# Choosing the experts: the ranking ahead of the embeddings' products, and fewer steps to the gather's row numbers

## The chip, the cores and the metric

The kernel runs on one core of a Trainium2 chip. The metric is the device time of one execution in microseconds (us), lower is better. TensorE (PE in the rows; PEld is its loading of weights), VectorE (DVE), ScalarE (ACT) and GpSimd (POOL) compute; SyncE (SP) issues most transfers.

## The reference, cut to what matters

Two layers of a decoder trunk work on 512 rows of 1024 numbers, in float32. Each layer mixes the positions (layer 0 with a gated MLP, layer 1 with sparse attention), normalizes, sends every row through two of 32 experts, normalizes again and adds a gated embedding. The change lies in the choice of experts:

```
def hier_moe(x, wg, bg, we, be, w_in, w_out):
    g_logit = (xt @ wg + bg).astype(jnp.float32)          # 4 groups
    g_sel = jnp.argmax(g_logit, axis=-1)
    p_g = jnp.take_along_axis(g_prob, g_sel[:, None], axis=1)[:, 0]
    e_logit = jnp.take_along_axis(e_logit, g_sel[:, None, None], axis=1)[:, 0]
    top_p, top_i = lax.top_k(jax.nn.softmax(e_logit, axis=-1), TOPK_E)
    top_p = top_p / jnp.sum(top_p, axis=-1, keepdims=True) * p_g[:, None]
    ...
    for g in range(N_EGROUPS):
        h = jnp.einsum('td,edf->tef', xt, w_in_g[g])
        a, b = jnp.split(h, 2, axis=-1)
        h = jax.nn.silu(a) * b * gate[:, g, :, None]
        out = out + jnp.einsum('tef,efd->td', h, w_out_g[g])
x = _layer_norm(ALPHA * x + ffn, ln2_g[i], ln2_b[i])
x = x + (p[i] @ ple_w[i]) * jax.nn.sigmoid(x @ ple_gw[i] + ple_gb[i])
```

## The kernel before

Nothing is scheduled by a planner: each engine has its own hand-written program, and semaphores tie them together. Three stretches of a layer matter here.

**The choice of experts.** When the last router product (PE, L1042) is out, `route` (called from the vector program) runs on VectorE: a long row of small operations in which `link` makes each wait for the one before. It picks two experts for each row and writes the picks as a bf16 matrix `MB` (L1385, semaphore `picks`). TensorE multiplies `MB` with the constants `strict` and `ones` (L1137 to L1140, 14 tiny products, semaphore `ranked`): that gives each row's rank within its expert and each expert's count. VectorE then works out, for each row and pick, a block of 64 rows (`unit`) and a place in it (`slot`), and makes two one-hot matrices, `UVH` and `RSH` (semaphore `coded`). TensorE multiplies these (L1146, the product of the units, semaphore `unit_ps`): the result lists for each block the rows that it gathers. VectorE turns it into `idx_row` and `idx_tok` (L1439 to L1442, semaphore `units_ready`). An expert with more than 64 rows gets further blocks behind the 32 ordinary ones; `meta` holds their experts and their number. The gates (softmax weights) are worked out here too; they are read only after all blocks, in `combine`.

**The embeddings' products.** Meanwhile TensorE does 8 products of the embeddings with `ple_w` (L1151, "pp" jobs, q = 0 to 7, each two matmuls in the source and four in the machine's program), and ScalarE copies each into `PP` (L712). `GATES_AT` and `UNITS_AT` say before which q TensorE does the ranking products and the product of the units; before they are 2 and 6. ScalarE does the exponentials of the gates (L829, L830) at the same q as the ranking.

**The blocks.** GpSimd gathers the rows of a block from `x_rows` in DRAM into `XG` (an indirect DMA, L600), TensorE turns them (L1159), ScalarE copies them to `XGT`, TensorE multiplies with the expert's first weights (L1167, 32 matmuls) and later with its second (L1181). The weights stand in rings of four, `wa` (2 MB each) and `wb` (1 MB each). SyncE loads the first four `wa`, three `wb` and one further pair before and during the choice of experts; the fourth `wb` (L441) waits for the last embedding product. The fifth `wa` (L450) waits until the first block's L1167 products are done, the fifth `wb` (L452) for its L1181. Blocks 4 to 19 come in loops.

Of the kernel before, what the change touches and what calls it, by code (L numbers as in the profile page):

```python
# [9 lines left out]
I32 = mybir.dt.int32  # L10
F32R = mybir.dt.float32r
U32 = mybir.dt.uint32
ALU = mybir.AluOpType
# [3 lines left out]
P = 128  # L17
# [6 lines left out]
T, D = 512, 1024  # L24
NT, KD, BANK = T // P, D // P, 512
# [4 lines left out]
NG, EPG = 4, 8  # L30
NE = NG * EPG
# [4 lines left out]
BLK = 64  # L36
NCH = T // BLK - 1
NOV = 2 * T // BLK - 1
NU = 48
NONE = 4096  # L40
GATES_AT, UNITS_AT = 2, 6
# [86 lines left out]
def trunk(nc, x, p, a_w_in, a_b_in, a_vn_g, a_vn_b, a_w_s, a_b_s, a_w_out,  # L128
# [54 lines left out]
    with ctx:  # L183
        def sb(name, shape, dt=F32):
            return ctx.enter_context(nc.sbuf_tensor(name, shape, dt))
# [14 lines left out]
        def sem(name):  # L200
            return ctx.enter_context(nc.semaphore(name))

        ps = ctx.enter_context(nc.psum_tensor("ps", [P, 8, BANK], F32))
# [7 lines left out]
        C = sb_twin("C", [P, 9216])  # L211
# [31 lines left out]
        def tmp(*dims, area=XT):  # L243
            v = cut(area, at[0], *dims)
            at[0] += int(np.prod(dims))
            return v

        gmax, gkey, gsum, m1, m2, key, dexp, den = (tmp(NT) for _ in range(8))
        geq, gsel, gexp, pen = (tmp(NT, NG) for _ in range(4))
# [5 lines left out]
        rank, base, eidx, blk, slot, unit, further_blk = (tmp(2 * NT) for _ in range(7))  # L255
        ints, inti, intc = (tmp(n).bitcast(I32) for n in (2 * NT, 2 * NT, NE))
# [3 lines left out]
        rowf, offs = tmp(NU, area=C), tmp(NU, area=C)  # L260
# [74 lines left out]
        picks, ranked, coded, unit_ps, units_ready = (sem(n) for n in ("picks", "ranked", "coded", "unit_ps", "units_ready"))  # L335
        xg_zero = sem("xg_zero")
# [72 lines left out]
        def _(sp):  # L409
# [46 lines left out]
            for l in range(DEPTH):  # L456
# [41 lines left out]
                sp.wait_ge(units_ready, l + 1)  # L498
# [28 lines left out]
        def _(pool):  # L527
# [42 lines left out]
            for l in range(DEPTH):  # L570
# [41 lines left out]
                def blocks(it, last):  # L612
                    static = isinstance(it, int)
                    num = (lambda a: a) if static else pool.snap
                    for j in range(RING):
                        first = static and it == 0 and j < 2
                        copies = j - 1 if first else it * (2 * RING) + (j - 2 if last else 2 * j - 2)
                        column = (lambda e: slice(e, e + 1)) if static else (lambda e: bass.ds(e, 1))
                        if not last:

                            copies = copies + (2 if first else 1)
                            pool.wait_ge(xg_used[l], num(it * RING + (j + 1)))
                            pool.sem_inc(passed, 1)
                            g.tensor_copy(stg[:, j:j + 1], idx_tok[:, column(num(it * RING + (RING + j)))]).then_inc(staged[l], 1)  # L624
                            pool.wait_ge(staged[l], num(copies))
                            pool.sem_inc(passed, 1)
                            gather(stg[:, j:j + 1], j, xg_full[j])
                        if not first:
                            store_block(num, column, it * RING + (j - 2), (j - 2) % RING, copies + 1)
# [10 lines left out]

                blocks(0, False)
# [8 lines left out]
                for s in range(RING):  # L650
                    pool.wait_ge(sc_done[s], 16 * NE // RING * (l + 1))
                further = pool.value_load(meta[0:1, NOV:NOV + 1], min_val=0, max_val=NOV)
# [40 lines left out]
        def _(act):  # L693
# [65 lines left out]
            for l in range(DEPTH):  # L759
# [128 lines left out]

                further = act.value_load(meta[0:1, NOV:NOV + 1], min_val=0, max_val=NOV)
# [121 lines left out]
        def _(pe):  # L1011
# [83 lines left out]
            for l in range(DEPTH):  # L1095
# [137 lines left out]

                pe.wait_ge(xg_full[0], 16 * (l * NE // RING + 1))
# [8 lines left out]

                further = pe.value_load(meta[0:1, NOV:NOV + 1], min_val=0, max_val=NOV)
# [112 lines left out]
        def route(dve, v, link, l):  # L1357
# [33 lines left out]
            def spread(row, n):  # L1391
# [3 lines left out]
            link(red(eidx, ew, AX.X, ALU.add))  # L1395
            link(v.memset(one, 1.0))
# [7 lines left out]
            link(red(base, ew, AX.X, ALU.add))  # L1404
            flat = EK.rearrange("p k t e -> p k (t e)")
# [4 lines left out]
            link(ts(inti, ints, 6, None, ALU.logical_shift_right))  # L1410
            link(v.tensor_copy(blk, inti))
# [3 lines left out]
            link(tt(unit, base, blk, ALU.add))  # L1415
            link(v.scalar_tensor_tensor(unit, unit, float(NE - 1), eidx, ALU.add, ALU.subtract))
            link(ts(further_blk, blk, 0.0, None, ALU.is_gt))
            link(tt(unit, unit, further_blk, ALU.mult))
# [4 lines left out]

            link(tt(whose[0:1], cin[0:1].unsqueeze(1).broadcast_to([1, NOV, NE]),
                    iota[0:1, 0:NOV].unsqueeze(2).broadcast_to([1, NOV, NE]), ALU.is_le))
            link(red(owner[0:1], whose[0:1], AX.X, ALU.add))
            link(ts(meta[0:1, 0:NOV], owner[0:1], float(NE - 1), None, ALU.min))
            link(v.tensor_copy(meta[0:1, NOV:NOV + 1], cin[0:1, NE - 1:NE]))
# [7 lines left out]

            dve.wait_ge(unit_ps, l + 1)
            rows, off = rowf[0:BLK], offs[0:BLK]
            link(ts(rows, ps[0:BLK, 2, 0:NU], float(NONE), None, ALU.add))  # L1439
            link(v.tensor_copy(idx_row[:], rows))  # L1440
            link(ts(off, rows, float(T), -float(T), ALU.is_ge, ALU.mult))
            tt(idx_tok[:], rows, off, ALU.add).then_inc(units_ready, 1)  # L1442
# [214 lines left out]
```

## Time and profile before

| | us |
|---|---|
| median of 3 runs | 1179.49 |
| range of the runs | 1179.13 to 1181.81 |
| the profiled execution | 1177.0 |
| its span, first to last instruction | 1175.2 |
| PE busy | 989.0 (84%) |
| DVE busy | 459.0 (39%) |
| chain that ended last: PE, DMA, DVE | 55%, 30%, 7% |

Times in rows are us from the start of the span. Layer 0 chooses its experts from 185 to 206 us and runs its blocks until 472; layer 1 does the same from 806 to 827 and until 1097. A busy PE is not a fast PE: the granted clock stands beside it in the windows.

### The profile page before, as it was taken

What the parts mean: (1) busy time and instruction counts of PE and PEld (TensorE: products, weight loads), DVE (VectorE), ACT (ScalarE), POOL (GpSimd) and SP (SyncE); (2) the same over time, 40 slices, a digit from 0 to 9 for tenths busy, and PEclk for the clock granted to TensorE, in tenths of its full rate; (3) what the DMA queues carried; (4) which work ended last, traced back from release to release, by engine and by line L of the source; (5) the groups of instructions that cost most, each with busy time, mean ns of one, the idle gap of its engine ahead of it and who ended that gap; (6) DMA issues with size and microseconds to landing.
All of it is one profiled execution on the core that took longest, in us unless ns stands there. A gap on an engine that the chain in (4) does not pass through costs nothing.

```text
span 1175.2 us, 14950 instructions
## 1 busy us (share of the span) xinstructions
PE 989.0 (84%) x5700; PEld 661.4 (56%) x5700; DVE 459.0 (39%) x835; ACT 318.9 (27%) x569; POOL 245.5 (21%) x356
## 2 busy tenths in 40 slices
PE   5999998798788888297999989898798778888398
PEld 4887785454444444186868557785454434444176
DVE  3348546021111111774359967546121111111573
ACT  3422313221122212313351355312221211212321
POOL 0002011342223221154100000012242222321135
PEclk9999997898999999598999999897899999989689
DMA  9524119699999999427322200119699999999601
GB/s 345 180 72 173 61 58 421 222 375 392 392 394 392 391 397 389 165 84 247 93 71 72 108 1 1 37 54 383 216 382 384 390 389 397 383 391 387 248 16 57
DMA packets 63718, 282.30 MB, mean 240 GB/s; under 512 B 17072, under 2 KB 20272, under 8 KB 47280
## 3 DMA queue, kind: packets, MB, share of 16 engines
q1 hardware_dynamic: 44896, 253.80, 56.1%
q0 software_dynamic: 11392, 21.00, 5.5%
q10 hardware_dynamic: 7376, 6.76, 1.8%
q8 instruction: 37, 0.61, 0.2%
q14 instruction: 17, 0.14, 0.0%
HBM read 275.23 MB, written 23.07 MB: 254 GB/s over the span
## 4 chain that ended last, share of the span: by engine, by line
PE 55%; DMA 30%; DVE 7%; issue 4%; ACT 2%; POOL 1%; SPq 1%; POOLq 0%; DVEq 0%
DMA wa<-in_e_w_in 28%; PE ps L1056 9%; PE ps L1058 9%; PE ps L1057 9%; PE ps L1167 9%; PE ps L1181 4%; PE ps L1031 3%; PE ps L1159 1%; PE ps L1005 1%; PE ps L1042 1%; PE ps L947 1%; PE ps L972 1%; PE ps L964 1%; PE ps L1151 1%; DMA B<-x_rows,idx_tok 1%
## 5 line engine op out<-in xcount | busy, mean ns | idle before, releaser
L1167 PE MATMUL ps<-wa,XT 128*64 128x256 f32 x1984 | 253.1, 413 | 75.8 <-DMA wa<-in_e_w_in 73.2
L1167 PEld LDWEIGHTS ps<-wa,XT 128*64 128x64 f32 x1984 | 154.1, 149 | 196.0 <-issue 97.5
L1550 DVE TENSOR_TENSOR XT<-XT,ps 128x128 f32<-128x128 f32 x64 | 18.5, 288 | 391.4 <-ACT XT L848 391.4
L1181 PE MATMUL ps<-wb,XT 128*64 128x512 f32 x496 | 119.7, 605 | 0.0
L844 ACT ACTIVATE XT<-ps 128x256 f32<-128x256 f32 x64 | 24.5, 383 | 291.8 <-PE ps L1167 291.8
L560 POOL TENSOR_SCALAR rstd<-mv 128x1 f32<-128x1 f32 x20 | 26.3, 1313 | 363.7 <-DVE mv L1484 363.7
L1058 PE MATMUL ps<-wb_r,XT_r 128*128 128x512 f32 x256 | 101.8, 398 | 0.0
L1031 PE MATMUL ps<-ident,X 128*128 128x128 f32 x192 | 31.5, 319 | 64.6 <-issue 39.3
L1553 DVE COPY B<-ps 64x512 f32<-64x512 f32 x64 | 44.4, 694 | 76.7 <-PE ps L1181 76.7
L1477 DVE TENSOR_TENSOR wa_r<-wa,wb_r 128x1024 fp32r<-128x1024 f32 x56 | 66.0, 1218 | 13.7 <-ACT wb_r L737 13.6
L605 POOL DMA_INDIRECT y_rows<-B,sts x60 | 56.2, 937 | 49.5 <-POOL sts L636 48.3
L1031 PEld LDWEIGHTS ps<-ident,X 128*128 128x128 f32 x192 | 26.4, 165 | 71.0 <-issue 51.6
L854 ACT ACTIVATE B<-ps 64x512 f32<-64x512 f32 x64 | 37.6, 588 | 95.5 <-PE ps L1181 95.5
L600 POOL DMA_INDIRECT B<-x_rows,stg x56 | 53.5, 956 | 45.9 <-POOL stg L624 43.3
L737 ACT ACTIVATE wb_r<-wa 128x1024 fp32r<-128x1024 f32 x56 | 55.7, 1047 | 18.4 <-issue 16.5
L1159 PEld LDWEIGHTS ps<-ident,B 64*128 64x128 f32 x512 | 37.3, 141 | 37.9 <-issue 37.9
L1056 PE MATMUL ps<-wb_r,B_r 128*128 128x512 f32 x128 | 52.8, 413 | 4.7 <-DVE XT_r L1471 4.7
L1159 PE MATMUL ps<-ident,B 64*128 64x64 f32 x512 | 46.1, 232 | 12.4 <-DMA B<-x_rows,idx_tok 12.4
L1181 PEld LDWEIGHTS ps<-wb,XT 128*64 128x64 f32 x496 | 30.2, 136 | 46.6 <-issue 46.6
L1058 PEld LDWEIGHTS ps<-wb_r,XT_r 128*128 128x128 f32 x256 | 49.5, 193 | 10.8
L1056 PE MATMUL ps<-wb_r,C_r 128*128 128x512 f32 x128 | 50.8, 397 | 3.6 <-DVE wa_r L1477 3.6
L1057 PE MATMUL ps<-wa_r,B_r 128*128 128x512 f32 x128 | 51.6, 403 | 0.0
(225 smaller groups left out, 1604.7 us busy)
## 6 DMA issues: line engine op xcount, KB each, us to landing
wa<-in_e_w_in SPq DMA_DIRECT2D x62, 2048.0 KB, 26.8
wb<-in_e_w_out SPq DMA_DIRECT2D x62, 1024.0 KB, 21.4
wa<-in_ple_gw SPq DMA_DIRECT2D x4, 2048.0 KB, 25.1
wa<-y_rows SPq DMA_DIRECT2D x8, 1024.0 KB, 8.0
wa<-in_a_w_in SPq DMA_DIRECT2D x3, 2048.0 KB, 13.8
wa<-in_b_w_in SPq DMA_DIRECT2D x3, 2048.0 KB, 8.7
wa<-in_a_w_out SPq DMA_DIRECT2D x2, 2048.0 KB, 7.9
x_rows<-C ACTq DMA_DIRECT2D x8, 512.0 KB, 2.9
```

The costliest lines, as they stand in the source:

```text
L600: pool.indirect_dma_start(XG[s], None, x_rows, bass.IndirectOffsetOnAxis(ap=col, axis=0), bounds_check=last_tok, oob_is_err=False).then_in ...
L605: pool.indirect_dma_start(y_rows, bass.IndirectOffsetOnAxis(ap=col, axis=0), src, None, bounds_check=last_row, oob_is_err=False).then_inc( ...
L737: s.activation(rounded(high), values, ACT.Copy).then_inc(wgt_high, 1)
L1031: last = nc.tensor.transpose(ps[:, 2 * (n % 2) + h, b * P:(b + 1) * P], src[:, k * P:(k + 1) * P], ident[:])
L1056: mm(bank, left_high, right_high, start=(k == 0), stop=False)
L1057: mm(bank, left_high, right_low, start=False, stop=False)
L1058: last = mm(bank, left_low, right_high, start=False, stop=(k == KD - 1))
L1159: last = nc.tensor.transpose(ps[:, k, b * BLK:(b + 1) * BLK], XG[slot][:, b * P:(b + 1) * P], ident[0:BLK, 0:BLK])
L1167: last = mm(ps[n * BLK:(n + 1) * BLK, 2 + k, 0:FF], XGT[k][:, c, :], tile[:, c, n * FF:(n + 1) * FF], start=(c == 0), stop=(c == KD - 1))
L1181: last = mm(ps[n * BLK:(n + 1) * BLK, 4 + 2 * k + n, :], HT[k][:, c, :], tile[:, c, n * BANK:(n + 1) * BANK], start=(c == 0), stop=(c == 1))
L1477: v.tensor_tensor(rounded(values), values, rounded(high), ALU.subtract).then_inc(wgt_low, 1)
L1553: return v.tensor_copy(YO[slot][:, BANK:], ps[BLK:2 * BLK, 5 + 2 * k, :])
```

## The change

Both constants go down by two: `GATES_AT` from 2 to 0 and `UNITS_AT` from 6 to 4. The 14 ranking products now stand ahead of all embedding products, and the product of the units behind four of them. In `route`, the block number is no longer cut out by a shift and two conversions, but had as rank minus slot, scaled by 1/64 within the next operation; `NE - 1 - eidx` is made before the wait for `ranked` and added to `base` behind it. The whole of "further block or not" is one operation. The row numbers `idx_tok` are made first and straight from PSUM, then `idx_row`; the experts of the further blocks and the gates come behind. The semaphores `rows_coded` and `further_known` guard what now comes later. The gates' numbers have a buffer of their own, `gate_tmp`, since the old place is overwritten by the first blocks.

```diff
-GATES_AT, UNITS_AT = 2, 6
+GATES_AT, UNITS_AT = 0, 4
...
+        gate_tmp = sb("gate_tmp", [P, 3 + NG, NT])
...
-                sp.wait_ge(units_ready, l + 1)
+                sp.wait_ge(further_known, l + 1)
...
+                pool.wait_ge(rows_coded, l + 1)
                 blocks(0, False)
...
+                pe.wait_ge(rows_coded, l + 1)
                 pe.wait_ge(xg_full[0], 16 * (l * NE // RING + 1))
...
+            link(ts(blk, eidx, -1.0, float(NE - 1), ALU.mult, ALU.add))
             link(v.memset(one, 1.0))
             dve.wait_ge(ranked, l + 1)
...
             link(red(base, ew, AX.X, ALU.add))
+            link(tt(base, base, blk, ALU.add))
...
             link(v.tensor_copy(ints, rank))
-            link(ts(inti, ints, 6, None, ALU.logical_shift_right))
-            link(v.tensor_copy(blk, inti))
             link(ts(ints, ints, BLK - 1, None, ALU.bitwise_and))
             link(v.tensor_copy(slot, ints))
 
-            link(tt(unit, base, blk, ALU.add))
-            link(v.scalar_tensor_tensor(unit, unit, float(NE - 1), eidx, ALU.add, ALU.subtract))
-            link(ts(further_blk, blk, 0.0, None, ALU.is_gt))
-            link(tt(unit, unit, further_blk, ALU.mult))
+
+            link(tt(blk, rank, slot, ALU.subtract))
+            link(v.scalar_tensor_tensor(unit, blk, 1.0 / BLK, base, ALU.mult, ALU.add))
+            link(v.scalar_tensor_tensor(unit, rank, float(BLK), unit, ALU.is_ge, ALU.mult))
             link(tt(unit, unit, eidx, ALU.add))
...
+            dve.wait_ge(unit_ps, l + 1)
+            codes, off = ps[0:BLK, 2, 0:NU], offs[0:BLK]
+            link(ts(off, codes, float(T - NONE), -float(T), ALU.is_ge, ALU.mult))
+            v.scalar_tensor_tensor(idx_tok[:], codes, float(NONE), off, ALU.add, ALU.add).then_inc(units_ready, 1)
+            ts(idx_row[:], codes, float(NONE), None, ALU.add).then_inc(rows_coded, 1)
+
             link(red(owner[0:1], whose[0:1], AX.X, ALU.add))
             link(ts(meta[0:1, 0:NOV], owner[0:1], float(NE - 1), None, ALU.min))
-            link(v.tensor_copy(meta[0:1, NOV:NOV + 1], cin[0:1, NE - 1:NE]))
+            dve.sem_inc(further_known, 1)
...
-            dve.wait_ge(unit_ps, l + 1)
-            rows, off = rowf[0:BLK], offs[0:BLK]
-            link(ts(rows, ps[0:BLK, 2, 0:NU], float(NONE), None, ALU.add))
-            link(v.tensor_copy(idx_row[:], rows))
-            link(ts(off, rows, float(T), -float(T), ALU.is_ge, ALU.mult))
-            tt(idx_tok[:], rows, off, ALU.add).then_inc(units_ready, 1)
```

POOL, ACT and PE also wait for `further_known` before they read the number of further blocks, behind the ordinary blocks.

TensorE's program in layer 0, from the turning of the embeddings (L1126) to the turning of the first block's rows (L1159), before:

```order
L1126 MATMUL ps<-ident,C 128x128 x8
L1151 MATMUL ps<-wb,C 128x512 x4
L1138 MATMUL ps<-XT,strict 128x32
...
L1140 MATMUL ps<-XT,ones 128x32 x4
L1151 MATMUL ps<-wb,C 128x512 x8
L1146 MATMUL ps<-C,XT 64x48 x8
L1151 MATMUL ps<-wb,C 128x512 x4
L1159 MATMUL ps<-ident,B 128x64 x8
```

and in the changed program, where L1133 turns the embeddings, L1145 to L1147 rank, L1158 are the embedding products, L1153 the units and L1166 turns the first block:

```order
L1133 MATMUL ps<-ident,C 128x128 x8
L1145 MATMUL ps<-XT,strict 128x32
...
L1147 MATMUL ps<-XT,ones 128x32 x4
L1158 MATMUL ps<-wb,C 128x512 x8
L1153 MATMUL ps<-C,XT 64x48 x8
L1158 MATMUL ps<-wb,C 128x512 x8
L1166 MATMUL ps<-ident,B 128x64 x8
```

The ranking moved ahead of all embedding products. Of these, two more stand behind the units than before, and so between the units and the first block.

VectorE's program from the one-hot matrices on, before (L1420 to L1422 the matrices, L1424 to L1428 the further blocks, L1431 to L1435 the gates, L1439 to L1442 the row numbers):

```order
L1422 TENSOR_TENSOR C<-C,val 128x384
L1424 TENSOR_TENSOR C<-XT,iota 1x480
L1426 TENSOR_REDUCE C<-C 1x15
L1427 TENSOR_SCALAR meta<-C 1x15
L1428 CAST meta<-XT 1x1
L1431 TENSOR_REDUCE XT<-XT 128x4
...
L1435 TENSOR_TENSOR gates<-gates,XT 128x4
L1439 TENSOR_SCALAR C<-ps 64x48
L1440 CAST idx_row<-C 64x48
L1441 TENSOR_SCALAR C<-C 64x48
L1442 TENSOR_TENSOR idx_tok<-C 64x48
```

and in the changed program:

```order
L1431 TENSOR_TENSOR C<-C,val 128x384
L1432 TENSOR_TENSOR C<-XT,iota 1x480
L1434 CAST meta<-XT 1x1
L1438 TENSOR_SCALAR C<-ps 64x48
L1439 SCALAR_TENSOR_TENSOR idx_tok<-ps,C 64x48
L1440 TENSOR_SCALAR idx_row<-ps 64x48
L1442 TENSOR_REDUCE C<-C 1x15
L1443 TENSOR_SCALAR meta<-C 1x15
L1447 TENSOR_REDUCE gate_tmp<-gate_tmp 128x4
```

`idx_tok` is now the second operation behind the wait for the units, where it was the fourth; the gates and most of the further blocks' work moved behind it.

## Rows read from the trace of the kernel before

**Rows 1.** The page: bytes moved in 40 slices, and landing times of two gathers.

```profile
GB/s 345 180 72 173 61 58 421 222 375 392 392 394 392 391 397 389 165 84 247 93 71 72 108 1 1 37 54 383 216 382 384 390 389 397 383 391 387 248 16 57
...
B<-x_rows,idx_tok POOLq DMA_INDIRECT x8, 5.4
```

**Rows 2.** The chain that ended last, in order of time: start, length, what.

```profile
200.23 0.70 DVE XT L1421
205.91 6.27 DMA B<-x_rows,idx_tok
212.31 1.10 PE ps L1159 x8
214.18 5.21 PE ps L1167 x32
220.80 3.67 PE ps L1167 x32
...
827.04 6.79 DMA B<-x_rows,idx_tok
835.84 5.00 PE ps L1167 x32
```

**Rows 3.** Timeline, layer 0's choice of experts: start, busy us, engine, what, idle before.

```profile
187.63 6.55 PE L1151 MATMUL ps<-wb,C 128*128 128x512 f32 x8 [0.73 <-issue]
...
190.83 0.29 DVE L1385 TENSOR_TENSOR XT<-XT 128x128 bf16<-128x128 f32 x1
...
192.06 0.09 DVE L1396 MEMSET XT<- 128x32 f32 x1
...
194.27 0.25 PE L1140 MATMUL ps<-XT,ones 128*128 128x32 bf16 x4
...
194.37 7.11 PE L1151 MATMUL ps<-wb,C 128*128 128x512 f32 x16
194.63 0.19 DVE L1398 TENSOR_SCALAR XT<-ps 128x32 int32<-128x32 f32 x1 [2.49 <-PE ps L1140]
...
200.96 0.56 DVE L1422 TENSOR_TENSOR C<-C,val 128x384 f32<-128x384 f32 x1
...
201.57 1.13 PE L1146 MATMUL ps<-C,XT 128*64 128x48 f32 x16
...
202.63 3.70 PE L1151 MATMUL ps<-wb,C 128*128 128x512 f32 x8
...
204.17 0.20 DVE L1439 TENSOR_SCALAR C<-ps 64x48 f32<-64x48 f32 x1
...
204.83 0.20 DVE L1442 TENSOR_TENSOR idx_tok<-C 64x48 uint32<-64x48 f32 x1
...
206.37 0.33 SPq L441 DMA_DIRECT2D wb<-in_e_w_out  x1
```

**Rows 4.** Windows of one us: busy PE, PEld, DVE, ACT, POOL; PEclk, DMA share, GB/s.

```profile
187.00:188.00 1.00, 0.37 (x1) 0.40 (x2) 0.90 (x6) 0.53 (x1) 0.00 (x0) 0.50 0.93 356
...
193.00:194.00 1.00, 1.00 (x3) 0.32 (x2) 0.00 (x0) 0.56 (x1) 0.00 (x0) 0.78 1.36 569
...
205.00:206.00 1.00, 1.00 (x4) 0.27 (x2) 0.03 (x1) 0.25 (x1) 0.09 (x1) 1.00 0.95 401
206.00:207.00 1.00, 0.34 (x1) 0.00 (x0) 0.00 (x0) 0.60 (x1) 0.96 (x1) 1.00 0.05 16
...
210.00:211.00 1.00, 0.00 (x0) 0.00 (x0) 0.00 (x0) 0.00 (x0) 0.66 (x1) 0.75 0.99 377
...
217.00:218.00 1.00, 1.00 (x11) 0.65 (x9) 0.00 (x0) 0.00 (x0) 0.00 (x0) 0.83 0.00 0
```

**Rows 5.** Timeline behind the first block: a slot's load, a later block at full clock.

```profile
219.57 0.36 SPq L450 DMA_DIRECT2D wa<-in_e_w_in  x1
...
224.41 0.71 PE L1159 MATMUL ps<-ident,B 64*128 64x64 f32 x8
```

**Rows 6.** Landing of GpSimd's transfers of `B` while weights stream, 261 to 440 us.

```profile
DMA to landing us min/median/max: 8.0/8.6/9.7
```

More of the change, by code:

```diff
@@ L246, in tmp @@
             return v
-        gmax, gkey, gsum, m1, m2, key, dexp, den = (tmp(NT) for _ in range(8))
-        geq, gsel, gexp, pen = (tmp(NT, NG) for _ in range(4))
+        gmax, gkey, m1, m2, key = (tmp(NT) for _ in range(5))
+        geq, gsel, pen = (tmp(NT, NG) for _ in range(3))
+        gate_tmp = sb("gate_tmp", [P, 3 + NG, NT])
+        gsum, dexp, den = (gate_tmp[:, n, :] for n in range(3))
+        gexp = gate_tmp[:, 3:, :].rearrange("p g t -> p (g t)").rearrange("p (t g) -> p t g", g=NG)
         em, eq = tmp(NT, NE), tmp(NT, NE)
@@ L254, in trunk @@
         cex, cin, extra, one, c0 = (tmp(NE) for _ in range(5))
-        rank, base, eidx, blk, slot, unit, further_blk = (tmp(2 * NT) for _ in range(7))
-        ints, inti, intc = (tmp(n).bitcast(I32) for n in (2 * NT, 2 * NT, NE))
+        rank, base, eidx, blk, slot, unit = (tmp(2 * NT) for _ in range(6))
+        ints, intc = (tmp(n).bitcast(I32) for n in (2 * NT, NE))
         RSH = tmp(2 * NT, BLK)
@@ L259, in trunk @@
         UVH, whose, owner = tmp(2 * NT, NU, area=C), tmp(NOV, NE, area=C), tmp(NOV, area=C)
-        rowf, offs = tmp(NU, area=C), tmp(NU, area=C)
+        offs = tmp(NU, area=C)
         XG, YO = ([B[h * BLK:(h + 1) * BLK, D * s:D * (s + 1)] for s in range(RING)] for h in range(2))
@@ L335, in trunk @@
         picks, ranked, coded, unit_ps, units_ready = (sem(n) for n in ("picks", "ranked", "coded", "unit_ps", "units_ready"))
+        rows_coded, further_known = sem("rows_coded"), sem("further_known")
         xg_zero = sem("xg_zero")
@@ L651, in _ @@
                     pool.wait_ge(sc_done[s], 16 * NE // RING * (l + 1))
+                pool.wait_ge(further_known, l + 1)
                 further = pool.value_load(meta[0:1, NOV:NOV + 1], min_val=0, max_val=NOV)
@@ L887, in _ @@
                     weights_high("g", l, n)
+                act.wait_ge(further_known, l + 1)
                 further = act.value_load(meta[0:1, NOV:NOV + 1], min_val=0, max_val=NOV)
@@ L1242, in _ @@
                 out_block((NE, 16 * (nb // RING + 1), NE - 2), 1, nb % RING)
+                pe.wait_ge(further_known, l + 1)
                 further = pe.value_load(meta[0:1, NOV:NOV + 1], min_val=0, max_val=NOV)
@@ L1425, in route @@
                     iota[0:1, 0:NOV].unsqueeze(2).broadcast_to([1, NOV, NE]), ALU.is_le))
+            link(v.tensor_copy(meta[0:1, NOV:NOV + 1], cin[0:1, NE - 1:NE]))
+            dve.wait_ge(unit_ps, l + 1)
[3 more added lines that the diff above has]
+            ts(idx_row[:], codes, float(NONE), None, ALU.add).then_inc(rows_coded, 1)
             link(red(owner[0:1], whose[0:1], AX.X, ALU.add))
             link(ts(meta[0:1, 0:NOV], owner[0:1], float(NE - 1), None, ALU.min))
-            link(v.tensor_copy(meta[0:1, NOV:NOV + 1], cin[0:1, NE - 1:NE]))
+            dve.sem_inc(further_known, 1)
             dve.wait_ge(gate_exp, 2 * (l + 1))
```

## The prediction

> **What bounds the kernel now.** I read four views in this order. The page's bytes per slice come first [rows 1]: in both layers' block stages the transfers run near 390 GB/s, slice after slice. There the expert weights set the pace. The slices before those (the eighth in layer 0, 222 GB/s, and the twenty-ninth, 216) are not full, and in them the choice of experts ends and the first blocks begin. The chain of waits shows what stands there [rows 2]: VectorE's one-hot matrices, the first gather, the turning of its rows, the first block's L1167 products. The timeline and the windows of one us then give the details [rows 3 to 5].
>
> The stage before the blocks matters for the end because of the rings. SyncE had all that it could load on its way early; that ran out at 206 us (401 GB/s in the window from 205, 16 in the next [rows 4]). The fifth 2 MB slot is issued at 219.57 us, right behind the first block's L1167 products, which end at 214.18 + 5.21 = 219.39 [rows 2, 5]. From then on the bytes are fixed and the stream is nearly without gaps, so **what makes the first block's L1167 end earlier moves the whole block stage by as much**. The fourth `wb` (1 MB) has to be moved in the pause too, and fits there before and after. Layer 1 repeats layer 0 some 621.1 us later, but for its gather, which lands after 6.79 us instead of 6.27 [rows 2]. I work in layer 0 and add layer 1.
>
> **The change part by part.** *The ranking ahead.* The picks are made at 190.83 + 0.29 = 191.12 us, but TensorE has begun two embedding products (L1151 x8) at 187.63, at clock 0.50 [rows 3, 4]. They take 6.55 us, the ranking ends at 194.52, and VectorE, which has stood for 2.49 us, goes on at 194.63. In the changed program TensorE waits for the picks and ranks at once; I put the end at 191.95 (the 14 products ended 0.34 us behind the other two, at full clock; alone and at half clock I give them 0.8). VectorE has then its own work: its last operation started at 192.06, one small operation (0.2 us) now comes before that, so it goes on at 192.35: 2.3 us earlier.
>
> *Fewer steps.* From 194.63 to the end of the matrices at 200.96 + 0.56 = 201.52 there are 22 operations, 6.89 us. Three of the small ones go and one comes (the fourth, which makes `blk`, is ahead of the wait and already counted): 20 operations. A small one with its link costs about 0.2 us, so this is 0.4 us less, and VectorE is ready at 192.35 + 6.5 = 198.8 instead of 201.52. This is 2.7 us, and I count **nothing** of it, for TensorE won't be there.
>
> *TensorE's side.* It can start the embedding products at 191.95 instead of 187.63, 4.3 us later, and now does four of them (16 instructions) before the units. At full clock 16 take 7.11 us, 0.444 each; at 0.50 I take twice that, 0.89. Before, the clock stayed low for 5.8 us from the start of these products: they began at 187.63, and the window of 193 to 194 has a mean of 0.78, so it rose at 193.44 [rows 3, 4]. I take the same 5.8 us, since these are the same products after a similar stretch. Then every us of low clock costs half a us: the units start at 191.95 + 7.11 + 5.8 / 2 = 202.0 us, 0.4 **later** than the 201.57 of before, although VectorE is ready 3.2 us earlier. The two other bounds for these 5.8 us: none at all (199.1), and 3.2 us, which is what the first block shows (from 214.18 to the rise at 217.34, by the mean of 0.83 [rows 2, 4]), giving 200.7.
>
> *Row numbers first.* The units take 1.13 us. Before, VectorE was busy with gates and further blocks until 204.17, and had `idx_tok` at 204.83 + 0.20 = 205.03 [rows 3]. Now it stands ready and needs two operations: 202.0 + 1.13 + 0.1 + 0.42 = 203.65. GpSimd issued its gather 0.88 us after `idx_tok`, so now at 204.5 instead of 205.91: 1.4 us earlier. Landing: the eight first gathers have a median of 5.4 us [rows 1], which gives 209.9; with the 6.27 of this one, 210.8. The fourth `wb`, issued at 206.37 beside the gather before [rows 3], is now issued behind it, which speaks for the shorter time.
>
> *What is late next.* Behind the units TensorE does two more embedding products than before. Before, these and the units ran from 201.57 to 202.63 + 3.70 = 206.33, 4.76 us; two more at full clock are 8 x 0.444 = 3.55. So TensorE is done at 202.0 + 8.3 = 210.3, a little behind the gather, and turns the first block's rows from 210.35, where it did at 212.31: **2.0 us** (layer 1: its products start at 813.1 and end at 831.5, and the turning was at 835.84 - 1.87 = 833.97: 2.5). TensorE's queue is the new bound there, not the gather.
>
> *The first block's clock.* Before, TensorE stood from 206.33 to 212.31, the clock fell at 210.5 (mean 0.75 from 210 to 211), 4.2 us after the last dense product, and the first block ran from 212.31 to 219.39, 7.08 us (layer 1: 1.87 + 5.00 = 6.87). Without that pause the clock stays up. Such a block costs 0.71 (turning) + 0.79 (ScalarE's copy and its two handovers) + 3.67 (products) = 5.17 us at full clock [rows 2, 5]: **1.9 us** and 1.7 us less.
>
> *At nothing.* `idx_row`, the experts of further blocks and the gates come behind `idx_tok`: most of the 2.65 us from 201.52 to 204.17 on VectorE, which then has nothing to do until the first block's hidden products. Without that cover they would cost those us again. ScalarE does the exponentials ahead of its first copy; the embedding products have four banks, so a copy may be late by several us. The last `wb` of the ring is issued 4 us later, for block 3, some 20 us ahead of its use. The new waits in front of the blocks and behind them find their semaphores long risen.
>
> Sum: (2.0 + 1.9) + (2.5 + 1.7) = 8.1 us. The profiled execution took 1177.0 us, so 1168.9 (span 1167.1); it lies 2.5 us below the median of the runs, to which the same gain applies: 1179.5 - 8.1 = **1171.4 us**.
>
> A rule of the skill bears on the gather. What rows show: while weights stream, GpSimd's transfers land after 8.0 to 9.7 us, median 8.6 [rows 6], and the old stream now overlaps the gather from 204.5 to 206. The Trainium skill ("DMA: Bandwidth & Descriptors", Issuing engines are not separate DMA queues) says that transfers of all issuing engines run on the same 16 DMA engines and interleave. By that rule an issue into the old stream buys nothing; it is the third rival below.
>
> **The rivals.** *First, the clock rises sooner* (3.2 us of low clock): 1.3 us less per layer, 1168.8 us. It goes with my forecast's case; without any low clock it would be 1165.6.
>
> *Second, the gather keeps its 6.27 and 6.79 us.* Then it lands at 210.8 and 832.4, 0.5 and 0.9 us behind TensorE: 1172.8 us. For it: those are this very transfer's times. Against: the fourth `wb` no longer comes beside it.
>
> *Third, the gather lands as in a full stream*, 8.6 us after issue: 213.1 and 834.2, later than now by 0.8 and 0.2 us, and the clock falls meanwhile, as before: 1180.5 us, no change. Against it: only 1.5 of its us would meet the old stream.
>
> *Fourth, slower: the clock doesn't rise.* TensorE now stands from 186.9 to 191.2 us, and the ranking's products have only 32 columns. Ahead of 187.63 it had only narrow products, and its clock was 0.50 [rows 4]. If it stays low during all 32 instructions, they take 28.4 us, the first block starts at 221.5 instead of 212.31, and with layer 1 the time is 1179.5 + 17.9 = 1197.4 us. It decides from about 13.6 us of low clock on: TensorE is done at 207.4 + half of them, against 212.31 + 1.9. For it speaks the pause, against it that the same products raised the clock after 5.8 us. The Trainium skill ("TensorE: Matmul & The Clock Gate", What's actually happening) says that the low clock is the default and that activity releases it, which is why I don't hold the low clock for lasting.
>
> *Fifth, the earlier start is lost again*: the block stage's end is set by something that does not move, and the time stays at 1179.5. Against it: the weights' transfers fill that stage, and the next thing behind them, the last products, waits for them.
>
> **How the numbers follow.** The forecast with the first rival: 0.61 (the first alone 0.15). Second 0.17. Third 0.08, fifth 0.09, fourth 0.05. About 0.3% (3.5 us) is what a measurement can tell from no change. Faster: 0.61 + 0.17 = 0.78; same: 0.17; slower: 0.05. The range goes from 1167.0, between the 3.2 us case and no low clock at all, to 1177.0, a gather that lands some 7.3 us after issue, together with the spread of the runs; outside are most of the third, fourth and fifth.
>
> **What would show it.** In the changed profile: the ranking near 191.5 and VectorE going on near 192.4; the units' product near 202 with VectorE waiting for it some 3 us; `idx_tok` at 203.6 and the gather at 204.5; TensorE's last embedding product at 210.3 with hardly a pause to the turning; clock 1.00 through the first block and 3.67 us for its products; the fifth `wa` issued near 215.6. The prediction is wrong if TensorE waits for the gather for more than 2 us, if the clock is low beyond 198, or if the `wa` comes earlier and the blocks still end at 472.

## The result, and the profile after

The changed kernel takes 1167.1 us (median of 5 runs, 1166.4 to 1168.2), the one before 1180.7 in the same comparison (5 runs, 1179.1 to 1181.8): ratio 0.9888, 95% interval 0.9873 to 0.9902. That is 13.2 us less, against 8.1 forecast; the time lies just inside the range, at its lower end, and that is luck: the forecast started from the 1179.5 us of three runs, and from there the ratio gives 1166.3, outside it. Single runs of the kernel before go from 1173.2 to 1182.5 us over all comparisons of this study, with medians of 1177.7 to 1180.7, so the gain is better read from the ratio than from two times. The profiled execution took 1167.1 us, its span 1165.3.

The page after: the span, and the bytes moved in 40 slices.

```profile
span 1165.3 us, 14948 instructions
...
GB/s 345 183 73 144 91 37 412 299 384 395 383 393 395 396 397 370 160 87 244 96 72 73 109 1 1 37 37 369 286 385 380 393 390 399 379 388 381 251 19 55
```

The eighth slice moves 299 GB/s where it moved 222 [rows 1], the twenty-ninth 286 for 216: the block stages begin earlier. The chain of waits, in order of time (start, length, what), answers to [rows 2]:

```profile
192.65 8.54 PE ps L1158 x16
201.19 1.06 PE ps L1153 x16
202.25 7.06 PE ps L1158 x16
210.73 3.67 PE ps L1174 x32
...
808.39 9.57 PE ps L1158 x16
817.96 1.06 PE ps L1153 x16
819.02 7.06 PE ps L1158 x16
827.50 3.67 PE ps L1174 x32
```

The gather is gone from it. From the ranking on it is TensorE alone: four embedding products, the units, four embedding products, then the first block, all 32 products at full clock (3.67 us, before 5.21 and 5.00). The timeline of layer 0 answers to [rows 3] and [rows 5]:

```profile
191.68 0.29 DVE L1394 TENSOR_TENSOR XT<-XT 128x128 bf16<-128x128 f32 x1
...
193.23 0.19 DVE L1408 TENSOR_SCALAR XT<-ps 128x32 int32<-128x32 f32 x1
...
199.14 0.56 DVE L1431 TENSOR_TENSOR C<-C,val 128x384 f32<-128x384 f32 x1
...
201.11 1.13 PE L1153 MATMUL ps<-C,XT 128*64 128x48 f32 x16
...
202.35 0.20 DVE L1438 TENSOR_SCALAR C<-ps 64x48 f32<-64x48 f32 x1 [1.93 <-PE ps L1153]
202.59 0.20 DVE L1439 SCALAR_TENSOR_TENSOR idx_tok<-ps,C 64x48 uint32<-64x48 f32 x1
...
203.67 1.04 POOL L604 DMA_INDIRECT B<-x_rows,idx_tok  x1 [19.05 <-DVE idx_tok L1439]
...
209.24 0.71 PE L1166 MATMUL ps<-ident,B 64*128 64x64 f32 x8
209.34 0.33 SPq L445 DMA_DIRECT2D wb<-in_e_w_out  x1
...
214.58 0.36 SPq L454 DMA_DIRECT2D wa<-in_e_w_in  x1
```

VectorE is done with its matrices at 199.70 and with two operations for the further blocks at 200.42; then it stands 1.93 us until TensorE has made the units. The turning of the first block's rows shows no idle time before it: TensorE comes straight from its queue. The fifth `wa` goes out at 214.58, where it was 219.57. And the window of the clock's rise (PEclk is the third number from the end), for [rows 4]:

```profile
195.00:196.00 1.00, 1.00 (x3) 0.47 (x2) 0.90 (x4) 0.00 (x0) 0.00 (x0) 0.66 0.96 410
```

A mean of 0.66 puts the rise at 195.68, 3.2 us after the embedding products began at 192.49. In the second profile of the same kernel it came at 197.4, 5.1 us after they began.

The start of the stage moves from execution to execution: in the fourteen profiles layer 0's picks end between 190.9 and 193.1 us, though VectorE's work ahead of them is the same in all. So the kernels are compared from the end of the picks of each layer (the bf16 row) on: start of the units' product, issue of the gather, turning of the first block, issue of the fifth `wa`. Each number is a row's start minus the picks' end (191.12 and 812.27 in the profile of before, 191.97 and 807.71 in that of after); how long the gather takes to land is counted from its issue. Two numbers are layer 0 and 1.

| kernel | units | gather issued | takes to land | turning | fifth wa |
|---|---|---|---|---|---|
| before | 10.5, 10.5 | 14.8, 14.8 | 6.3, 6.8 | 21.2, 21.7 | 28.4, 28.8 |
| before, second profile | 10.5, 10.6 | 14.8, 14.9 | 6.1, 7.0 | 21.1, 22.0 | 28.4, 30.7 |
| after | 9.1, 10.2 | 11.7, 12.7 | 4.8, 4.6 | 17.3, 18.3 | 22.6, 23.7 |
| after, second profile | 10.1, 10.1 | 12.6, 12.7 | 3.7, 4.5 | 18.2, 18.3 | 23.5, 23.6 |

The fifth `wa` comes 5.8 and 5.1 us earlier in the first pair of profiles and 4.9 and 7.1 in the second: 10.9 and 12.0 us in all. From there to the issue of the last scatter of the stage it takes 252.4 and 256.8 us after, 252.2 and 255.6 before (second profiles: 252.5 and 256.1, 253.9 and 255.3): the block stage as a whole has moved. The ratio's 13.2 us is 1 to 2 us more than these rows carry.

### The profile page after: what moved, and what is told of

The parts are those of the page before. It is cut to its first block, busy times and chain, and to the rows that moved or that the text cites. A ratio compares the mean times of both kernels' runs of the same rounds, so it can differ in the third digit from the quotient of the medians.

```text
span 1165.3 us, 14948 instructions
## 1 busy us (share of the span) xinstructions
PE 979.1 (84%) x5700; PEld 657.1 (56%) x5700; DVE 457.9 (39%) x831; ACT 319.1 (27%) x569; POOL 245.7 (21%) x356
## 4 chain that ended last, share of the span: by engine, by line
PE 55%; DMA 30%; DVE 7%; issue 4%; ACT 2%; POOL 2%; SPq 1%; POOLq 0%; DVEq 0%
DMA wa<-in_e_w_in 28%; PE ps L1063 9%; PE ps L1064 9%; PE ps L1065 9%; PE ps L1174 9%; PE ps L1188 4%; PE ps L1158 3%; PE ps L1038 2%; PE ps L1166 1%; PE ps L1012 1%; PE ps L1049 1%; PE ps L954 1%; PE ps L979 1%; PE ps L971 1%; PE ps L991 1%
## 5 line engine op out<-in xcount | busy, mean ns | idle before, releaser
L1174 PE MATMUL ps<-wa,XT 128*64 128x256 f32 x1984 | 246.7, 405 | 81.2 <-DMA wa<-in_e_w_in 78.9
L1174 PEld LDWEIGHTS ps<-wa,XT 128*64 128x64 f32 x1984 | 151.4, 146 | 197.3 <-issue 97.2
L1559 DVE TENSOR_TENSOR XT<-XT,ps 128x128 f32<-128x128 f32 x64 | 18.4, 288 | 383.1 <-ACT XT L854 383.1
L1486 DVE TENSOR_TENSOR wa_r<-wa,wb_r 128x1024 fp32r<-128x1024 f32 x56 | 66.0, 1219 | 12.6 <-ACT wb_r L743 12.5
L1064 PE MATMUL ps<-wa_r,C_r 128*128 128x512 f32 x128 | 51.0, 399 | 0.0
L1064 PE MATMUL ps<-wa_r,XT_r 128*128 128x512 f32 x128 | 51.0, 398 | 0.0
## 6 DMA issues: line engine op xcount, KB each, us to landing
wb<-in_e_w_out SPq DMA_DIRECT2D x62, 1024.0 KB, 22.1
```

What stands on the lines that cost most here:

```text
L1064: mm(bank, left_high, right_low, start=False, stop=False)
L1174: last = mm(ps[n * BLK:(n + 1) * BLK, 2 + k, 0:FF], XGT[k][:, c, :], tile[:, c, n * FF:(n + 1) * FF], start=(c == 0), stop=(c == KD - 1))
L1486: v.tensor_tensor(rounded(values), values, rounded(high), ALU.subtract).then_inc(wgt_low, 1)
```

## The experiments

Twelve experiments ran, in three groups, each beside runs of the kernel before on the same chip. The first four ask which part of the change brings the gain.

**Only the order on TensorE.** The kernel before with

```diff
-GATES_AT, UNITS_AT = 2, 6
+GATES_AT, UNITS_AT = 0, 4
```

> The kernel before with only the two constants changed (ranking ahead of all embedding products, the units behind four of them); VectorE's steps, gates and row numbers stay as before. Queue theory (TensorE's queue is the bound in front of the first block, and its clock stays up there): TensorE does exactly what it does in the changed kernel, and VectorE's later row numbers (some 0.5 us) still let the gather land before TensorE is done, so nearly the whole gain comes: 11 to 13.5 us, 1167 to 1169 us. Row-number theory (the gain is the shorter way to the row numbers): under 3 us.

Measured: 1169.2 us (1167.2 to 1171.1), ratio 0.9917 (0.9904 to 0.9930), 9.8 us of 1179.1. The turning stands 18.2 us behind the picks in both layers, as in the second profile after. So the order alone gives three quarters of the gain or more; the row-number theory's "under 3" is refuted, but the 11 us at least of the queue theory were not reached by the median either (the interval gives 8.3 to 11.3). From the picks to the fifth `wa` this profile has the second profile's times of after (23.5 and 23.5 us); whether VectorE's part adds the missing 2 to 3 us elsewhere stays open.

**Only VectorE's part.** The changed kernel with

```diff
-GATES_AT, UNITS_AT = 0, 4
+GATES_AT, UNITS_AT = 2, 6
```

> The changed kernel with the constants of before (2 and 6): only VectorE's steps, the row numbers first and gates and further blocks behind. TensorE is at the units at 201.5 us as before, the row numbers are there some 1.6 us earlier, and the gather should take some 5 us as there is less of its load beside it, so the first block starts 1.6 to 2.7 us earlier per layer. Queue theory: 3 to 6 us in all, up to 9 if the shorter pause keeps TensorE's clock up in the first block. Row-number theory: 11 us or more, nearly all of it.

Measured: 1166.5 us (1165.1 to 1167.9), ratio 0.9890 (0.9876 to 0.9904), 13.0 us. I had put 3 to 6 us for the queue theory, 9 at most. So one half of the change alone gives all of its gain, the other half alone most of it, and both together no more. The turning stands 16.6 and 17.0 us behind the picks, 4.6 and 4.7 less than before, though the gather is issued only 3.4 and 1.8 us earlier: it also lands sooner, in 5.0 and 4.0 us. Layer 0's first block did not even keep the clock: its products took 6.09 us, and the fifth `wa` came at 24.7 (layer 1: 3.67 us and 22.3). In that layer the clock had also risen 3.0 us after the embedding products began, where it took 5.8 before, and part of the earlier issue is owed to that.

**The pause filled.** Kernel before, behind the last embedding product, into a bank of PSUM that nobody reads (the six products are additional work, their results are unused):

```diff
+                for _ in range(6):
+                    mm(ps[:, 3, :], PTT[:, 0, 0:P], PTT[:, 1, :], start=True, stop=True)
```

> The kernel before with 6 more products (12 instructions of 512 columns, some 5.3 us at full clock) behind the last embedding product of each layer, into a PSUM bank that nobody reads: TensorE does not stand between the last embedding product and the first block, and nothing else moves. If the low clock of the first block costs what the profile said, the gain is 1.9 + 1.7 = 3.6 us; since the runs of before lie 3.7 us above its profiled execution, it may be up to 7 us (the low clock lasting for all 32 products in other executions). Rival: the clock of the first block is worth nothing, as something else frees the slot: 0.

Measured: 1174.7 us (12 runs, 1170.3 to 1180.1), ratio 0.9964 (0.9952 to 0.9977), 4.2 us. The interval, 2.7 to 5.7 us, holds the 3.6 that the forecast gives the first block's clock. The profile adds a reservation. In layer 1 the block ran in 3.67 us; in layer 0 not, as its windows show (PEclk third from the end):

```profile
213.00:214.00 1.00, 0.50 (x2) 0.00 (x0) 0.00 (x0) 0.00 (x0) 0.00 (x0) 1.00 1.12 226
214.00:215.00 1.00, 0.61 (x8) 0.57 (x8) 0.00 (x0) 0.00 (x0) 0.00 (x0) 1.00 0.45 82
...
216.00:217.00 1.00, 1.00 (x7) 0.66 (x7) 0.00 (x0) 0.00 (x0) 0.77 (x1) 0.52 0.00 0
```

The fill ended at 213.5, and the clock fell at 216.0, just as the block's products began. Filling most of a pause does not always keep the clock up.

**The kernel before, again.**

> The kernel before once more, for a second profile and for the spread. The profiled execution of before took 1177.0 us, and the median of five runs was 1180.7. If the low clock in the first blocks is longer in most executions, this profile shows over 5.2 and 5.0 us for their 32 products, and a time near 1180. If the two first blocks again take 5.2 and 5.0 us at some 1180 us, the 3.7 us are elsewhere.

Measured: 1179.6 us (12 runs, 1175.0 to 1181.6), ratio 0.9998 (0.9984 to 1.0011). Its profiled execution took 1181.6 us, and its chain in layer 1 has

```profile
830.81 7.04 DMA B<-x_rows,idx_tok
...
837.99 1.09 PE ps L1159 x8
...
839.85 6.60 PE ps L1167 x32
```

6.60 us for the first block, where [rows 2] had 5.00. So in these rows the low clock costs the first block's products 1.3 to 2.9 us, by execution (3.67 us at full clock). That carries 1.6 us of the difference of 4.6 between the two profiled times of before; the rest is spread over other stages.

The second group takes up the surprise of the second run: why does the gather land sooner? Before, SyncE's 1 MB for the fourth `wb` went out 0.5 us behind the gather.

**The gather first.** Kernel before, with one wait more in SyncE's program:

```diff
+                sp.wait_ge(xg_full[0], 16 * (l * NE // RING + 1))
                 load_wb(WB_E[l] + RING - 1, wb[(WB_E[l] + RING - 1) % RING], e_w_out[l, RING - 1].rearrange(ROWS_IN, p=P))
```

> The kernel before with one wait more: SyncE issues the ring's fourth wb load (1 MB) only when the first gather of the layer has landed. Before, that load went out 0.5 us behind the gather, and the gather took 6.1 to 7.0 us; where the load went out 2 us or more behind it (steps_only, order_only, the changed kernel), it took 3.9 to 5.0. Race theory (the 1 MB beside the gather holds its rows up): the gather lands after some 4 us, the first block starts 2 to 3 us earlier per layer, and as TensorE then stands 3 to 4 us instead of 6, part of the block's clock is kept: 5 to 8 us less, 1171 to 1174.5. Rival (the landing was long because the old weight stream had only just ended): no change, 1179.3.

Measured: 1169.1 us (1164.1 to 1173.0), ratio 0.9929 (0.9909 to 0.9950), 8.4 us. Its chain in layer 0:

```profile
205.57 3.00 DMA B<-x_rows,idx_tok
208.57 0.14 issue
208.71 0.70 PE ps L1160 x8
...
210.17 5.28 PE ps L1168 x32
```

The gather lands in 3.0 us (2.9 in layer 1) instead of 6.1 to 7.0, and the first block is turned at 17.8 and 17.4 behind the picks. The race theory holds, and its size was too small: the turning comes 3.4 and 4.3 us earlier, where 2 to 3 were expected. One wait, and nothing of the change, brings most of the change's gain. TensorE still stood before the block, and its products took 5.28 us (5.25 in layer 1); the turning is as early as in the changed kernel, the `wa` about 1 us later (24.7, 24.3).

**Units later.** Changed kernel with `UNITS_AT = 6`:

> The changed kernel with the product of the units behind six embedding products instead of four (ranking still first). TensorE's last embedding product ends at the same time, 209.3 us, but the units start 3.55 us later (204.7), the gather at 207.3, landing near 212. If the end of TensorE's queue and the gather are two bounds of which the later counts, the first block starts some 3 us later per layer and its clock may fall: 1173 to 1177. If only TensorE's queue counts, it stays at 1167.

Measured: 1169.5 us (1168.2 to 1170.6), ratio 0.9927 (0.9909 to 0.9944), 8.6 us; the expectation was 1173 at least. The direction is right: the turning comes at 19.3 and 18.5 and now waits for the gather, 0.97 us in layer 0. But with the old stream over and the `wb` load 2.2 and 2.3 us behind it, the gather landed in 3.1 and 3.0 us, not the 4.8 that I had used, and the first block kept its clock (3.67 us).

**Ranking after one product.** The changed kernel twice, with 1 and 5 and with 1 and 4:

```diff
-GATES_AT, UNITS_AT = 0, 4
+GATES_AT, UNITS_AT = 1, 5
```

> The changed kernel with one embedding product ahead of the ranking, in the 4 us in which TensorE stands before the picks, and the units behind five. TensorE is done earlier by one product and its clock rises earlier. Units some 8.6 us behind the picks (changed kernel 9.1 to 10.3), gather landing some 15.4 us behind them, TensorE done at 15.0; first block 15.5 us behind the picks against 17.3 and 18.3: 2 to 2.8 us less per layer, 1162 to 1163.5 us. If neither bound is left (another thing frees the slot), 1167.

> The same with the units behind four products in all (one ahead of the ranking, three behind). The units then wait for VectorE's matrices, 7.7 us behind the picks, and TensorE has one more product behind them: gather landing at 14.3, TensorE done at 15.9 to 16. First block some 0.4 us later per layer than with five: 1163 to 1164.5 us.

Measured: 1168.4 us (1165.7 to 1174.1), ratio 0.9932 (0.9909 to 0.9956), and 1169.3 us (1168.2 to 1171.1), ratio 0.9926 (0.9909 to 0.9944). Neither is faster than the changed kernel; both expectations missed. TensorE and VectorE did as foreseen: the units at 8.6 and 8.1 (with four: 7.8 in both layers), the gather issued at 11.1 and 10.6 (10.3 in both). But the gather then took 5.6 and 7.6 us, and with four products 6.6 and 8.3:

```profile
L604 POOL DMA_INDIRECT B<-x_rows,idx_tok x1: 1040/1040/1040, 821.3 to 821.3; - x1
...
DMA to landing us min/median/max: 8.3/8.3/8.3
```

(gathers of `B` in layer 1 of the kernel with 1 and 4; it is the first one's landing). What was won ahead of the issue was lost behind it: the first block is turned at 16.8 and 18.3 (with four products 17.1 and 18.7). TensorE was done early and stood until the gather landed, and in one layer of each kernel its clock fell, so the block's products cost more too. Layer 1 of the kernel with 1 and 5:

```profile
822.22 0.82 PE L1166 MATMUL ps<-ident,B 64*128 64x64 f32 x8 [3.77 <-issue]
823.81 6.42 PE L1174 MATMUL ps<-wa,XT 128*64 128x256 f32 x32 [0.78 <-ACT XT L846]
```

The fifth `wa` came at 22.1 and 26.5. The next runs ask whether the stream of the first weights, still moving until some 15 us behind the picks, is the third bound.

The last group separates the load beside the gather from the stream before it, and looks at what the pause in the stream is worth.

**Fewer steps only.** The changed kernel with the constants of before, and the wait for `unit_ps` with the row numbers moved back behind `owner`, `meta` and the gates:

```diff
-GATES_AT, UNITS_AT = 0, 4
+GATES_AT, UNITS_AT = 2, 6
...
-            dve.wait_ge(unit_ps, l + 1)
...
             link(red(owner[0:1], whose[0:1], AX.X, ALU.add))
...
             link(tt(gates[:, 1, :], gates[:, 0, :], dexp, ALU.mult))
+
+            dve.wait_ge(unit_ps, l + 1)
...
```

> The changed kernel with the constants of before (2 and 6) and with gates and further blocks ahead of the row numbers again: only the fewer steps are left, with the two operations to the row numbers. Row numbers some 13.1 us behind the picks (before 13.9, steps_only 10.6 and 12.1), the gather at 14.0, and the 1 MB load 1.3 us behind it instead of 0.5. By lead alone (the race theory) the landing is between the 6.1 to 7.0 us of before and the 3.9 to 5.0 of a lead of 2 us and more: first block 1 to 2.5 us earlier per layer, 1174 to 1177 us.

Measured: 1169.5 us (1167.7 to 1173.9), ratio 0.9922 (0.9897 to 0.9947), 9.2 us; expected were some 3 to 6. The row numbers came when expected (13.1 and 12.7 behind the picks), and the timeline of layer 0 shows what follows:

```profile
205.79 1.04 POOL L604 DMA_INDIRECT B<-x_rows,idx_tok  x1 [21.35 <-DVE idx_tok L1450]
206.83 0.33 SPq L445 DMA_DIRECT2D wb<-in_e_w_out  x1
```

The gather leads the 1 MB by 1.04 us (layer 1: 1.05) instead of 0.5, and it landed in 3.3 and 3.7 us instead of 6.1 to 7.0. So 0.8 and 1.2 us of earlier issue turned into 3.8 and 4.4 us at the turning of the first block. The gather is issued earlier here as well as with more lead; the filled pause tells the two apart. In its layer 1 the gather went out 14.2 us behind the picks, as here (14.0 and 13.5), with the load 0.50 us behind it,

```profile
829.78 1.04 POOL L600 DMA_INDIRECT B<-x_rows,idx_tok  x1 [21.50 <-DVE idx_tok L1445]
830.28 0.33 SPq L441 DMA_DIRECT2D wb<-in_e_w_out  x1
```

and it took 6.5 us. The lead makes the difference.

**One product first, and the gather first.** `GATES_AT, UNITS_AT = 1, 5` and the wait of the gather-first kernel in one:

> One embedding product ahead of the ranking, the units behind five, and SyncE's fourth wb load waits for the first gather's landing. In gates_1_units_5 TensorE was done 15 us behind the picks and that load went out there, while the gather, issued at 11 in the old weight stream, landed at 16.7 and 18.2. If the load held it up, it lands near 16.5 in both layers and the first block ends at 21.9 behind the picks (changed kernel 22.5 and 23.5): 1164.5 to 1166 us. If it is the old stream alone, layer 1's gather lands at 18 again and nothing changes against 1167.

Measured: 1168.8 us (1167.5 to 1173.3), ratio 0.9916 (0.9892 to 0.9940). The gather, issued at 11.0 and 10.3, landed at 16.6 and 18.4, hardly other than without the wait (16.7, 18.2). So here it is not the 1 MB, which leaves the old stream; the next run takes that away. Why layer 1's lands later than one issued 2.4 us after it (after: issued 12.7, landed 17.3 and 17.1) stays open.

**The further pair of weights later.** The changed kernel, with the same wait ahead of the 3 MB that block 20 uses:

```diff
+                sp.wait_ge(xg_full[0], 16 * (l * NE // RING + 1))
                 sp.dma_start(OWA, e_w_in[l, ASIDE].rearrange(ROWS_IN, p=P)).then_inc(aside_full, 16)
```

> The changed kernel, but the further pair of weights (3 MB, used by block 20) is loaded only when the first gather has landed, so the old stream ends some 7.5 us earlier. The gather then meets no other load and lands 3 us after issue, but TensorE's queue still ends 17.3 to 18.3 us behind the picks, so the first block does not move. The 3 MB and the wb's 1 MB (10.3 us at 390 GB/s) then start at 15 instead of filling the time before, and run some 3 to 4 us over the first free slot. If the block stage is bound by its bytes, it costs 3 to 4 us per layer: 1173 to 1175 us. If the pause in the stream is not on the path, 1167.

Measured: 1176.4 us (12 runs, 1173.6 to 1181.0), ratio 0.9979 (0.9965 to 0.9993), some 8 us above the changed kernel beside it. Windows of this kernel, then of the changed kernel's second profile (last number GB/s): one inside the pause, and for each kernel the 23.6 us from layer 0's picks to the fifth `wa`:

```profile
202.00:204.00 2.00, 2.00 (x19) 1.30 (x18) 0.23 (x2) 0.60 (x1) 0.00 (x0) 1.00 0.00 0
192.31:215.91 23.60, 22.67 (x105) 11.68 (x106) 9.67 (x38) 5.77 (x12) 5.00 (x6) 0.88 0.66 246
...
191.84:215.44 23.60, 22.68 (x107) 11.78 (x108) 9.66 (x37) 5.89 (x12) 4.98 (x6) 0.88 0.84 340
```

The stream is silent, the gather lands in 3.0 us in both layers where the changed kernel, issuing it at the same time, took 3.7 and 4.5, and the turning (18.3, 18.4) and the fifth `wa` (23.7, 23.8) stand where they did. But from there the stage takes 258.2 and 260.5 us instead of 252.5 and 256.1. By the windows 2.2 MB less had moved by then in layer 0 (94 GB/s less for 23.6 us), which at 390 GB/s are an estimated 5.7 us, and the stage is 5.7 us longer; in layer 1 the windows give 6.0, and it is some 4.5 us longer. TensorE runs its first six blocks at the changed kernel's pace, though the third and fourth gather landed after 9.6 and 11.0 us beside the loads, and first stands for the weights of the seventh (the changed kernel for those of the ninth):

```profile
250.67 3.67 PE L1175 MATMUL ps<-wa,XT 128*64 128x256 f32 x32 [1.61 <-DMA wa<-in_e_w_in]
```

So the block stage is bound by its bytes, and what has not moved when the fifth `wa` goes out is paid for behind it, even with every engine on time. The stream's silence of some 8 us per layer does not cost its whole length, as the pause ahead of the fifth `wa` takes up a part. The size is near what was expected (8 us for 6 to 8), the time 1.4 us above the range.

The other kernels bear the prediction's path out. In all of them the same loads have moved when the fifth `wa` goes out, and there the `wa` of both layers together comes 2.7 to 10.9 us earlier than in the first profile of before, the times are 4.2 to 13.2 us shorter, and the two numbers are never more than 3 us apart. In this kernel alone the `wa` comes 9.8 us earlier and the time is 2.5 us shorter.

**The changed kernel, again.**

> The changed kernel once more beside these three, for a second profile and its spread: 1166.5 to 1168.5 us, the first block's products all at full clock in both layers (5.2 us from turning to their end), 17.3 to 18.3 us from the picks to the turning of the first block, set by how long TensorE's clock stays low.

Measured: 1168.4 us (5 runs, 1163.9 to 1169.1), ratio 0.9897 (0.9871 to 0.9924). Its rows stand in the table above: the first block takes 5.16 us from turning to end in both layers.

## Why the prediction was right or wrong

Right: the sign, what follows behind, and the place of the new bound. Too small: the sum, 8.1 us against 13.2 by the ratio (11.6 to 15.0 by its interval; 12.2 in the second comparison). Of this the first pair of profiles places 7.3 us at the turning, where 4.5 were forecast, and 3.6 in the first block, as forecast; the second pair 6.7 and 5.3. The rest is not placed by any row here.

*VectorE's own gain is worth nothing in the new order.* Right as far as the first block: its matrices were ready 7.7 us behind the picks (7.7 forecast) and it stood until the units, and the order alone turns the block as early as the second profile after. (Where the prediction has VectorE ready 3.2 us earlier, its own sum gives 2.7; no term uses it.)

*TensorE's side.* This is the term that was mis-sized. Forecast: the turning 2.0 and 2.5 us earlier, with 5.8 us of low clock. Measured from the picks: 3.9 and 3.4 us in the first pair of profiles, 2.9 and 3.8 in the second. The low clock lasted 3.2 us in one case and 5.1 to 5.3 in the others, and the embedding products began 0.5 us behind the picks, not 0.8. Taking one reading of the clock's rise as the value, for two layers that agreed by chance, was the weak step. The first rival (the clock rises sooner) is what happened in layer 0 of the profile.

*The end of TensorE's queue, not the gather, is the new bound.* Right in both profiles after: the gather lands 0.8 to 1.9 us before the turning. But the margin is that small, and all three bounds (the queue at 17.3 to 18.3, the old stream, which let no gather land before 16.3, and the 1 MB) lie within two us. That is why each half of the change alone gives most of the gain or all of it.

*The gather's landing.* I had it at 5.4 us, and said that the fourth `wb` going out behind it speaks for a shorter time. It was 3.7 to 4.8. The 5.4 is the median of eight gathers, four of each layer, and so mostly of later ones; the first of a layer took 6.3 and 6.8 us. What I did not see is that this load was the larger part of the wait in the kernel before: without it beside, the same gather takes 3.0 us. My sum holds only because TensorE's queue decides; with VectorE's part alone it would have said 3 to 6 us, and 13 came.

*The first block's clock.* Right in its size in the first pair of profiles (7.08 and 6.87 us became 5.16, 1.9 and 1.7 less), too small in the second: there layer 1's first block takes 8.5 us before (22.0 to 30.5 behind the picks). Filling the pause brought 4.2 us, with the clock falling in layer 0 all the same.

*What costs nothing.* Right: the stage behind has the same length within 1.4 us, the gates and further blocks hide, the new waits don't show.

*The rivals.* The second (the gather keeps its 6.3 us) and the fourth (the clock doesn't rise) did not come; in the profiles read for it, the low clock lasted 3.0 to 6.0 us from the start of the embedding products. The fifth (the start is lost again) is refuted by the stage's length. The third is the instructive one. In the changed kernel it did not decide, yet it is real: a gather issued at 10.3 us into the old stream took 6.6 and 8.3 us, and one issued at 14.0 with the stream ending took 3.3. The Trainium skill ("DMA: Bandwidth & Descriptors", Issuing engines are not separate DMA queues) has the transfers of all engines interleave on the same 16 DMA engines. The traces agree: issued at the same time, the gather took 3.7 and 4.5 us beside the end of the old stream and 3.0 without it.

## What to carry to other kernels

Where a small transfer is on the path, look at what else goes out within a us of it: here a 1 MB load behind the gather by 0.5 us doubled its landing, by 1 us it did not, and one wait in the other queue was worth 8 us. Where a stage is bound by its bytes, ask of every edit ahead of it when the stream's first slot comes free and how many bytes have moved by then. When several bounds lie within a few us, remove each alone before adding up gains, since two edits that each bring all of it bring no more together.

## What the runs showed that I had not expected

The landing of the same first gather: 6.1 to 7.0 us with 1 MB issued 0.5 us behind it, 3.3 and 3.7 with 1.04 us, 2.9 to 3.1 with no load for 2 us behind it and the old stream over or nearly so, 5.6 to 8.3 when issued 4 to 5 us before the end of a full stream. Why half a us more of lead halves the landing was not tried. TensorE's clock fell 2.5 us after the last dense product in one place (the filled pause), 2.9 in layer 0 of the kernel with VectorE's part only and 4.2 in the kernel before, and rose 3.0 to 6.0 us after the embedding products began; two layers with the same number in one profile did not mean that the number is fixed.
